# A hybrid attention and convolution layer on eight cores: sums of squares from token-major rows on ScalarE, low halves on VectorE, a new order of items

## The edit

The sums of squares are no longer POOL's. `x_own` gets memory of its own (`h`) and is loaded behind item 6; ACT squares its two blocks of rows with their sums accumulated, scaled to a mean (L512 of the kernel after). For the halo, of which no token-major rows are loaded, ACT squares the transposed tile, DVE adds over the 8 feature tiles, and one matmul with ones sums over partitions. The rope table and the constants are loaded behind item 7. POOL makes no low half any more: the weights' and the mix's are all DVE's. `y` takes over the memory of `x`. The order of the items changes from slot 14 on, and most slots of the tables move. Two waits are added on ACT in the attention (for `p_turned` and `pv_done` of the unit two before).

```diff
-ITEMS = [("Q", 0), ("Q", 1), ("Q", 2), ("Q", 3), ("G", 0), ("G", 1), ("K", 0), ("V", 0),
-         ("H", 0), ("C", 0), ("H", 1), ("B", 0), ("C", 1), ("G", 2), ("B", 1),
-         ("H", 2), ("C", 2), ("G", 3), ("B", 2), ("A", 0), ("H", 3), ("C", 3), ("A", 1),
-         ("A", 2), ("B", 3), ("O", 4), ("O", 5), ("A", 3), ("O", 6), ("O", 0),
-         ("O", 1), ("O", 7), ("O", 2), ("O", 3)]
+ITEMS = [('Q', 0), ('Q', 1), ('Q', 2), ('Q', 3), ('G', 0), ('G', 1), ('K', 0), ('V', 0), ('H', 0), ('C', 0), ('H', 1), ('B', 0), ('C', 1), ('G', 2), ('H', 2), ('C', 2), ('B', 1), ('G', 3), ('H', 3), ('B', 2), ('C', 3), ('A', 1), ('A', 2), ('A', 3), ('B', 3), ('A', 0), ('O', 4), ('O', 5), ('O', 1), ('O', 6), ('O', 2), ('O', 7), ('O', 0), ('O', 3)]
...
-SUM_SLOT, SUM_AT = 5, 7
-SPREAD_SLOT, SPREAD_AT = 6, 4
+SQUARE_SLOT = 3
+SUM_SLOT = 6
+SUM_AT = 3
+MEAN_SLOT = 4
+SPREAD_SLOT = 6
+SPREAD_AT = 5
+R_SLOT = 3
...
-HIGH_SLOT = {("K", 0): 8, ("Q", 0): 8, ("Q", 1): 9, ("Q", 2): 10, ("Q", 3): 11}
-LOW_SLOT = {("K", 0): 8, ("Q", 0): 8, ("Q", 1): 9, ("Q", 2): 10, ("Q", 3): 11}
-QK_SLOT = [11, 13, 15, 17]
-TURN_SLOT = [s + 3 for s in QK_SLOT]
-PV_SLOT = [s + 6 for s in QK_SLOT]
-TURN_AT, PV_AT = 7, 4
+HIGH_SLOT = {('K', 0): 8, ('Q', 0): 9, ('Q', 1): 10, ('Q', 2): 11, ('Q', 3): 12}
+LOW_SLOT = {('K', 0): 8, ('Q', 0): 8, ('Q', 1): 8, ('Q', 2): 11, ('Q', 3): 12}
+K_SPREAD_SLOT = 10
+QK_SLOT = [11, 13, 16, 18]
+TURN_SLOT = [14, 18, 19, 21]
+PV_SLOT = [19, 21, 23, 24]
+TURN_AT = 6
+PV_AT = 6
...
-LO_BY_POOL = [11, 12, 14, 15]
-MIX_LO_BY_POOL = 7
-X_OWN_SLOT = 12
+ROWS_SLOT = 6
+ROPE_SLOT = 7
+G_FIN_SLOT = 12
...
+                if j == ROWS_SLOT:
+                    sp.dma_start(h[:, :, :], x_own.rearrange("b p d -> p b d")).then_inc(x_own_in, 16)
+                if j == ROPE_SLOT:
+                    sp.dma_start(rope_t[:, :, :], rope).then_inc(rope_in, 16)
...
-            for i in range(KT // 2):
-                for piece, (k0, k1, j0, j1) in enumerate(PIECES):
-                    if j0 == 0 and 2 * i <= k0 < 2 * i + 2:
-                        pool.wait_ge(x_piece_in[piece], 16)
-                own_x = x[:, 2 * i:2 * i + 2, HALO:]
-                pool.tensor_tensor(sq[i], own_x, own_x, ALU.mult).then_inc(pool_squared, 1)
...
+            def square_rows():
+
+                act.wait_ge(x_own_in, 16)
+                for b in range(BLOCKS):
+                    act.activation(squares[b], h[:, b], ACT.Square, scale=D_MODEL ** -0.5,
+                                   accum_out=mean[:, b:b + 1]).then_inc(rows_squared, 1)
...
+                if un >= 2:
+                    act.wait_ge(p_turned, un - 1)
...
+                if un >= 2:
+                    act.wait_ge(pv_done, un - 1)
...
+                if s == SQUARE_SLOT - 1:
+                    act.activation(halo_squares, x[:, :, 0:HALO], ACT.Square, scale=D_MODEL ** -0.5)\
+                        .then_inc(halo_squared, 1)
+                if s == SQUARE_SLOT:
+                    square_rows()
...
+            def add_halo_squares():
+                dve.wait_ge(halo_squared, 1)
+                dve.tensor_reduce(halo_square_sum[:, :], halo_squares.rearrange("p (k t) -> p t k", k=KT),
+                                  mybir.AxisListType.X, ALU.add).then_inc(halo_added, 1)
...
-                if RAW <= s + LO_AHEAD < N and s + LO_AHEAD not in LO_BY_POOL:
+                if RAW <= s + LO_AHEAD < N:
                     split_w(s + LO_AHEAD)
```

More of the change, by code:

```diff
@@ L91 @@
 BANKS = 3
[L92 to L110 removed]
+HI_AHEAD = 4
+LO_AHEAD = 3
+SQUARE_SLOT = 3
[5 more added lines that the diff above has]
+R_SLOT = 3
+EARLY_GATE_SLOT = {('G', 0): 6, ('G', 1): 8}
+V_TURN = 11
+ROTATE_SLOT = {('K', 0): 7, ('Q', 0): 7, ('Q', 1): 8, ('Q', 2): 9, ('Q', 3): 10}
+HIGH_SLOT = {('K', 0): 8, ('Q', 0): 9, ('Q', 1): 10, ('Q', 2): 11, ('Q', 3): 12}
[6 more added lines that the diff above has]
+PV_AT = 6
+assert all(ITEMS[s][0] != "O" for s in [*TURN_SLOT, *PV_SLOT, SUM_SLOT, SPREAD_SLOT])
+for slots in (ROTATE_SLOT, HIGH_SLOT, LOW_SLOT):
+    assert [slots[item] for item in ROPED] == sorted(slots[item] for item in ROPED)
+ROWS_SLOT = 6
+ROPE_SLOT = 7
+G_FIN_SLOT = 12
 WARM_UP = 12
@@ L179, in hybrid_layer @@
         inv = sb("inv", [P, UNITS, GROUP])
-        mean = sb("mean", [P, TILES])
+        mean = sb("mean", [P, BLOCKS])
+        halo_square_sum = sb("halo_square_sum", [P, HALO])
+        mean_eps = sb("mean_eps", [P, TILES])
         r = sb("r", [P, TILES])
@@ L188, in flat @@
             return buf[:, :, :].rearrange("p k t -> p (k t)")
-        sq = [flat(buf)[:, i * 2 * T:(i + 1) * 2 * T].rearrange("p (k t) -> p k t", k=2)
-              for buf, i in ((y, 0), (y, 1), (attn, 0), (u, 0))]
-        sq_halo = flat(y)[:, 4 * T:4 * T + KT * HALO].rearrange("p (k t) -> p k t", k=KT)
+        squares = (flat(u)[:, 0:D_MODEL], flat(th))
+        halo_squares = flat(attn)
         rot_a, rot_b = (flat(buf)[:, 0:2 * W].rearrange("p (i t) -> p i t", i=2) for buf in (y, attn))
@@ L239, in hybrid_layer @@
         x_halo_hi = sem("x_halo_hi")
+        rows_squared = sem("rows_squared")
+        halo_squared = sem("halo_squared")
+        halo_added = sem("halo_added")
         r_half_done = sem("r_half_done")
@@ L300, in lo_done @@
         def lo_done(j):
-            if j in LO_BY_POOL:
-                return w_lo_pool, LO_BY_POOL.index(j) + 1
-            return w_lo, j + 1 - len([i for i in LO_BY_POOL if i < j])
+            return w_lo, j + 1
         def mix_lo_ready(tile):
-            i = MADE_AT[tile]
-            return (mix_lo_pool, i + 1) if i < MIX_LO_BY_POOL else (mix_lo_done, i + 1 - MIX_LO_BY_POOL)
+            return mix_lo_done, MADE_AT[tile] + 1
         def bank(j):
@@ L489, in _ @@
                     add_o(PV_SLOT.index(s))
-                if s + LO_AHEAD in LO_BY_POOL:
-                    split_w(s + LO_AHEAD)
                 if s in TURN_SLOT:
                     triangles(TURN_SLOT.index(s))
-                if item_at(s - 3, "BA") is not None and MADE.index(ITEMS[s - 3]) < MIX_LO_BY_POOL:
-                    low_mix(s - 3)
-            pool.wait_ge(mix_lo_done, KT - MIX_LO_BY_POOL)
+            pool.wait_ge(mix_lo_done, KT)
             pool.wait_ge(g_fin_in, 16)
@@ L936, in _ @@
                     times_b(s - 1)
-                if item_at(s - 2, "B") is not None and MADE.index(ITEMS[s - 2]) >= MIX_LO_BY_POOL:
-                    low_mix(s - 2)
                 if s in QK_SLOT:
                     maxima(QK_SLOT.index(s))
-                if item_at(s - 3, "A") is not None and MADE.index(ITEMS[s - 3]) >= MIX_LO_BY_POOL:
+                if item_at(s - 3, "A") is not None:
                     low_mix(s - 3)
+                if item_at(s - 2, "B") is not None:
+                    low_mix(s - 2)
                 for item in ROPED:
@@ L1041, in sums @@
             def sums():
-                pe.wait_ge(pool_squared, OWN_SQUARES)
-                pe.wait_ge(halo_squared, 1 + HALO_ADDS)
-                for t in range(TILES):
-                    squares = sq[0][:, 0, (t - 1) * P:t * P] if t else sq_halo[:, 0]
-                    mm = pe.matmul(sums_of_squares[:, t:t + 1], squares, ones[:, :], start=True, stop=True)
-                mm.then_inc(summed, 1)
+                pe.wait_ge(halo_added, 1)
+                pe.matmul(halo_sums, halo_square_sum[:, :], ones[:, :], start=True, stop=True).then_inc(summed, 1)
             def spread_r():
```

61 lines of the change are left out of this document (17 added, 44 removed).

## The program it belongs to

```python
xn = rms_norm(h, norm_g)                      # y * rsqrt(mean(y*y) + 1e-5) * g
proj = einsum('bsd,de->bse', xn, w_in)        # 1024 -> 512+128+128+512+4*512
q, k, v, g_attn, b_gate, c_gate, h_in, g_conv = split(proj)
q, k = partial_rope(q), partial_rope(k)       # first 16 of 64 dims
attn = sliding_window_sink_attention(q, k, v, sinks)
y_attn = attn * silu(g_attn)
y_conv = b_gate * causal_short_conv(c_gate * h_in, conv_w) * silu(g_conv)
h = h + einsum('bse,ed->bsd', concatenate([y_attn, y_conv]), w_out)
return rms_norm(h, final_g)
```

## Where the time went without the edit

| | value |
|---|---|
| timed runs | 147.44 us median of 3 (146.68 to 147.68) |
| profiled execution, span of the slowest core (2) | 149.7 us |
| spans of the eight cores | 141.2 to 149.7 us |
| busy: PE, DVE, ACT, POOL | 126.4, 111.9, 86.3, 65.2 us |
| DMA | 22.61 MB, 151 GB/s over the span |

### Its profile

One profiled execution on the slowest core, in us unless ns is written; L12 is line 12 of the kernel. 1 busy time (PEld: TensorE's weight loads), 2 busy tenths in 40 slices (PEclk: granted clock), 3 DMA queues, 4 the chain that ended last, 5 costly groups with the idle time before them and its releaser, 6 DMA issues.

```text
span 149.7 us, 2756 instructions; the slowest of 8 cores (141.2 to 149.7 us)
## 1 busy us (share of the span) xinstructions
PE 126.4 (84%) x832; PEld 120.5 (81%) x832; DVE 111.9 (75%) x175; ACT 86.3 (58%) x189; POOL 65.2 (44%) x64
## 2 busy tenths in 40 slices
PE   5846669988999407996999999999999999999930
PEld 5846669987999307996999999999999898888820
DVE  1369999976699999999698889879946966601651
ACT  4466558266586067673993999957659633001351
POOL 3139948702409900292039282798953530000430
PEclk9999999999999965988888888888888888888875
DMA  2799995999999440407044242546561400000033
GB/s 76 188 226 304 241 289 154 262 316 289 334 291 366 130 160 0 138 15 247 28 142 145 93 140 76 172 139 206 168 218 64 142 0 0 0 4 0 0 140 140
DMA packets 12623, 22.61 MB, mean 151 GB/s; under 512 B 1472, under 2 KB 7872, under 8 KB 12608
## 3 DMA queue, kind: packets, MB, share of 16 engines
q1 hardware_dynamic: 12464, 22.43, 48.5%
q10 hardware_dynamic: 144, 0.00, 0.1%
HBM read 21.38 MB, written 1.05 MB: 150 GB/s over the span
## 4 chain that ended last, share of the span: by engine, by line
PE 48%; DVE 12%; issue 11%; DMA 11%; SPq 7%; ACT 5%; POOL 2%; ACTq 1%; POOLq 0%; DVEq 0%
PE ps_proj L1036 26%; DMA w_raw<-in_w_items 11%; PE ps_s L1113 8%; PE ps_t L1113 4%; SPq L366 3%; PE ps_o L1105 3%; PE ps_r L1113 2%; PE ps_o L1113 2%; SPq L361 2%; DVE k_st L773 2%; SPq L367 2%; DVE x_lo L727 2%; ACT w_split L524 1%; PE ps_s L1079 1%; PE ps_t L1091 1%
## 5 line engine op out<-in xcount | busy, mean ns | idle before, releaser
L1036 PE MATMUL ps_proj<-x_hi,w_split 128*128 128x256 f32 (+2 forms) x320 | 68.1, 306 | 1.7 <-DVE y L852 1.1
L1036 PEld LDWEIGHTS ps_proj<-x_hi,w_split 128*128 128x128 f32 x320 | 56.8, 212 | 2.2 <-issue 2.1
L1036 PE MATMUL ps_proj<-x_lo,w_split 128*128 128x256 f32 (+2 forms) x160 | 48.6, 304 | 0.0
L524 ACT ACTIVATE w_split<-w_raw 128x1024 fp32r<-128x1024 f32 x30 | 31.6, 1054 | 7.9 <-DMA w_raw<-in_w_items 6.4
L719 DVE TENSOR_TENSOR w_split<-w_raw,w_split 128x1024 fp32r<-128x1024 f32 x26 | 35.0, 1354 | 1.5 <-ACT w_split L524 1.4
L1036 PEld LDWEIGHTS ps_proj<-x_lo,w_split 128*128 128x128 f32 x160 | 33.9, 212 | 0.2
L449 POOL TENSOR_TENSOR y<-y,r_all 128x256 f32<-128x256 f32 x4 | 5.5, 1371 | 23.7 <-DVE y L825 23.7
L1017 PE MATMUL ps_proj<-x_hi,w_split 128*128 128x256 f32 x48 | 10.5, 293 | 6.2 <-DVE w_split L732 6.2
L1017 PEld LDWEIGHTS ps_proj<-x_hi,w_split 128*128 128x128 f32 x48 | 8.1, 190 | 7.1 <-issue 7.0
L1079 PE MATMUL ps_s<-k_st,q_st 128*128 128x256 f32 x32 | 5.8, 337 | 6.7 <-DVE q_st L780 6.7
L1079 PEld LDWEIGHTS ps_s<-k_st,q_st 128*128 128x128 f32 x32 | 5.2, 247 | 6.9 <-issue 6.9
(11 more groups left out here) (137 smaller groups left out, 272.6 us busy)
## 6 DMA issues: line engine op xcount, KB each, us to landing
w_raw<-in_w_items SPq DMA_DIRECT2D x30, 512.0 KB, 4.5
w_raw<-in_w_items SPq DMA_DIRECT2D x7, 256.0 KB, 5.8
x<-in_x_t SPq DMA_DIRECT2D x8, 128.0 KB, 5.5
x<-in_x_own SPq DMA_DIRECT2D x1, 1024.0 KB, 10.3
out<-x SPq DMA_DIRECT2D x3, 256.0 KB, 2.3
x<-in_x_t SPq DMA_DIRECT2D x1, 512.0 KB, 9.3
x<-in_g_final SPq DMA_DIRECT2D x1, 512.0 KB, 11.7
rope_t<-in_rope SPq DMA_DIRECT2D x1, 384.0 KB, 9.9
```

What stands on the lines that cost most here:

```text
L524: act.activation(w_split[:, j % SPLIT, 0], w_raw[:, j % RAW], ACT.Copy).then_inc(w_hi, 1)
L1036: mm = pe.matmul(bank(j), w_split[:, j % SPLIT, w, k * P:(k + 1) * P], (x_hi, x_lo)[v][:, k, W - n:], start=k == 0 and i == 0, stop=k == K ...
```

## A guess before measuring

DVE, stalled by POOL's SBUF work, was taken to set the pace to about 70 us, TensorE afterwards. Slot 14 starting 6.7 to 6.8 us earlier, subtracted from the median 147.44, gave 140.6 us, range 133.5 to 144.5.

## On the chip

New time over old: 0.967, so faster.

The changed kernel took 142.62 us (median, 142.11 to 144.32) where the kernel before took 147.24 on the same chip: a ratio of 0.967, 95% interval 0.9625 to 0.9722, so 3.3% faster. The forecast was 140.6, within 133.5 to 144.5. The sign and the range held; the gain is 4.6 us and not 6.8.

What follows compares the result with a forecast made beforehand.

Steps and rivals of the forecast that it cites:

- The pair of 1.1: K's two low-half subtractions on DVE, forecast to fall from 5.38 us to 1.1 together, saving 4.3.
- The last piece's subtraction: Stage one on DVE: without POOL's squares it ends about 19.4 us, not 22.4, so item 6 is requested 3.0 earlier.
- rival (d): DVE not relieved: stretches are its own or come from POOL's other work; 8.5 us stay, 149.1 us; chance 0.07.
- the two intervals of DVE: DVE from first rotation to Q1's low half, 10.7 us instead of 18.4; from there to slot 14, 14.8 us.
- rival (c): x_own's 1 MB load lands at 31 us, not 28, moving all behind it by 3: 143.6 us; chance 0.10.
- DVE's rotations start at 38.7: K's copy waits behind item 10's split on ScalarE, so DVE's rotations start at 38.7 us, not 38.31.
- The reduction: DVE's sum of the halo squares in stage one, priced 1.14 us, between 0 and 1.8.
- Scores still past 53: Sign of being wrong: first scores at slot 11 start past 53 us; forecast was near 49.4.
- another granted clock on the slowest core: Sign of being wrong: the slowest core's clock changes; core 2 had a mean of 0.860.
- Tail unchanged: Behind slot 14 PE's instructions keep number and shape, 72.5 us; DVE's 4.0 us of added work is hidden on core 2.
- rival (a): Without PE's hole the 0.81 clock stays away and the slowest core becomes like core 0: 133.8 us; chance 0.15.
- rival (b): The 0.81 clock comes sooner, from 21 us, stretching products to slot 11 by 3.2 us: 142.4 us; chance 0.10.

Runs made afterwards that it cites:

- e2: Kernel before, with VectorE instead of GpSimd subtracting the low halves of items 11, 12, 14, 15 and the first seven mix tiles; 146.01 us against 151.37.
- e3: Changed kernel with the low-half subtractions of four items and seven mix tiles put back on GpSimd; 152.81 us against 151.37 for the kernel before.
- e5: Changed kernel as it is, run again on another chip; 148.06 us against 151.82 for the kernel before.
- e9: Changed kernel as it is, run a third time beside the kernel before; 141.78 us against 145.30, ratio 0.9759.
- e1: Changed kernel with VectorE's negation of the sinks moved from slot 4 to slot 9; 146.72 us against 151.37 for the kernel before.
- e7: Changed kernel with the old order of the 34 items; 151.87 us against 148.06 for the changed kernel, ratio 1.003 to the kernel before.

## Afterwards

### Why the prediction was right, and where it was not

**Right: who bounds, and why.** DVE paced the kernel to slot 14, and POOL's subtractions stretched it. e2 and e3 show it from both sides. The pair of 1.1 is as told, and so on core 2 is the absence of a half level at slot 11 (core 3 had one there, 51 to 55 us, after 2.15 us of idling). The last piece's subtraction ended at 20.3 where 19.4 was forecast, because its ScalarE half was 0.8 later than in the earlier trace rows.

**Too narrow: which DVE instructions are stretched.** The prediction named those with two SBUF inputs. The negation has one, and it took 1.39 to 1.76 us beside POOL's rope scaling (core 2 of the first profile, cores 1 and 2 of e5, core 6 of e9) and 0.17 without. So a small part of rival (d), a stretch by POOL's other work, did occur.

**Right: the two intervals of DVE.** From the first rotation to Q1's last low half: 42.33 to 52.64, 10.3 us (10.7 forecast). From there to slot 14 at 67.21, 14.6 us (14.8). The 8.5 us of rival (d) did not stay. One figure of rival (c) does not follow: by its own rate (3 us late costs 3) x_own would cost the whole gain of 6.8 when 6.8 us late, not over 9.

**Wrong: "DVE's rotations start at 38.7".** They started at 42.33 on core 2, and this is the term that was mis-sized: by 3.6 us, of which the two intervals gave 0.6 back, so slot 14 came 3 late. The structure was as told (K's copy behind item 10's high half), but that half started at 40.45 and not at 36.8. Two things hold it.

- On every core items 8 to 10 are queued on ScalarE behind r_all, and where their weights are in time K's copy follows r_all by 4.4 us (at 37.68, 39.02 and 40.59 on cores 6, 4 and 5 of the first profile, with r_all at 33.29, 34.62 and 36.19). The forecast had 1/rms at PE near 32 and took the way there for free. The spread comes at 34.15 on core 2 and r_all at 34.84; on the fastest two cores r_all is at 33.3. The sums stand in the fourth step of K's product, which itself started at 30.55 and not at 29.4, and the mean, 1/rms and the spread follow.
- On core 2 item 8's weights come later still, at 37.97, and K's copy is 6.9 us behind r_all. Ahead of them in the DMA queue stand x_own (landed at 30.25 and not 28, three quarters of rival (c)) and three constants whose issues took 4.1 us, which the prediction had left out.

It had also left out DVE's wait of 2.75 for the constants at 35.73, where the change had moved the negation, though e1 shows that taking out this wait alone brings nothing. The reduction was 2.01, priced 1.14 with a bound of 1.8.

**Two signs of being wrong that did show.** "Scores still past 53": they started at 53.55 on core 2 where 49.4 was forecast, and not because DVE was late, for Q1's low half ended at 52.64. PE itself came late, since V's product had waited 2.70 us for item 7's low half and ran its first steps at the half level. And "another granted clock on the slowest core": 0.904 instead of 0.860.

**Right on the earliest cores, late on the others.** Rotations at 38.7 and slot 14 at 64.1 were forecast for core 2. Cores 6 and 0 made both (rotations at 38.66 and 38.70, slot 14 at 63.5 and 63.6), core 2 and the later cores neither. The DMA queue's rows in e9_changed_third, core 0:

```profile
17.82 0.35 SPq L362 DMA_DIRECT2D w_raw<-in_w_items  x1
```

and core 6:

```profile
21.03 0.35 SPq L362 DMA_DIRECT2D w_raw<-in_w_items  x1
```

Core 6 asks for item 6 3.2 us later than core 0, since ScalarE had waited 2.70 us for stage one's last piece of weights there; its slot 14 starts at 67.7 against 64.7, and its span is 140.1 against 137.1. The request is not all of it: core 1 asks at 19.20 and starts slot 14 at 67.3, for its item 8's weights kept ScalarE waiting 1.67 us. In the kernel before the cores lay closer together: requests for item 6 within 1.3 us (21.94 to 23.23) and slot 14 within 2.3, now 3.7. What evened them there is not shown. A forecast from one core's rows gave the kernel a gain that only the luckier cores have.

**Right: "Tail unchanged".** From slot 14 to the end: 72.3 us on core 0 before (142.9 - 70.6), 72.4 on core 0 in e9 (137.1 - 64.7), both near the full clock; 78.8 on core 2 before at 0.81 and 78.7 on core 6 of e5 (145.6 - 66.9). DVE's further work is hidden. e7 shows that this held only through the new order, which the text passed over at no price: right for order and slots as changed, and 4 to 6.5 us for the new slots on the old order.

**The clock.** The forecast kept 0.81 for all of the second half on the slowest core. In the first comparison's profile core 2 took 74.0 us behind slot 14 instead of 78.8, for 0.81 came and went; on cores that had none before, the same pieces cost 1.9 us (74.3 against 72.4 at full clock). This is something of rival (a) and of rival (b) at once, and neither gave the number. It explains why the two profiled spans differ by 8.5 us and the medians only by 4.6: 3.7 of it is slot 14, 4.8 is core 2's clock, and the profiled execution of before had four cores at 0.81 from 64 us on.

**The sum again**: 4.6 us at slot 14 on the mean core instead of 6.8, and no net change of clock, would make 147.24 - 4.6 = 142.6, as measured. But the time is the slowest core's, and the last slot 14 gained only 3.7 in the profiled executions, so the fit is in part luck: that the clock's two effects nearly cancelled over the timed runs is not shown. On the other two chips the medians fell by 3.8 and 3.5, and cores of like clock by 4.0 to 4.3. So about 4 us of the forecast 6.8 is the schedule's gain.

### What to carry to other kernels

Look for an engine's stretched instructions and ask what the neighbour was doing; here taking eleven subtractions off GpSimd was nearly the whole gain (3.5 of about 4 us on cores at a high clock). When a bound is lifted, the next one is a chain through several queues, so follow one value (here 1/rms) through each engine's queue before calling a step free, and do it on the slowest and the fastest core. New slots must be judged with the order that they were made for: on the old order they cost the whole gain.
